# Hybrid attention block on eight cores: the streamed key/value part is reordered, and GpSimd leaves it

### What is the reference?

```python
mod = (jax.nn.silu(c) @ w_ada[l] + b_ada[l]).astype(x.dtype)[:, None, :]
sh1, sc1, gt1, sh2, sc2, gt2 = jnp.split(mod, N_MOD, axis=-1)

h = rms_norm(x, g_pre_mix[l]) * (1.0 + sc1) + sh1
proj = h @ w_in[l]
q, kc, vc, ksl, vsl, kwn, vwn, nsa_g, u, br_g = jnp.split(proj, IN_SPLITS, axis=-1)
...
x = x + gt1 * rms_norm(y, g_post_mix[l])
h = rms_norm(x, g_pre_mlp[l]) * (1.0 + sc2) + sh2
y = jnp.square(jax.nn.relu(h @ w_fc1[l])) @ w_fc2[l]
x = x + gt2 * rms_norm(y, g_post_mlp[l])
```

### What does the change do?

- `kv_lo` (eight subtractions, 128x792) moves from GpSimd to VectorE.
- The pieces of `w_ada` come in the order scale 0, then scale k+1 and shift k in each step, into eight buffers in place of four. `a_mix` of step k+1 is made before `h_lo` of step k.
- The high and low part of the shift are made per step (128x128), and the bias rows are multiplied inside the stream, into banks 6 and 7.
- The sums of squares are taken within the last step, after tile 2; the RMS row follows it.
- `c` is loaded as one row, and TensorE makes its copy for all partitions with two matmuls.
- Two steps on `h_own` move between the A tiles 3 and 4; `w1` and the first three weight buffers are loaded after the last piece has been used.

```diff
-ADA_COL = [2 * _k for _k in range(KT)] + [2 * _k + 1 for _k in range(KT)]
+ADA_COL = [0]
+for _k in range(KT):
+    ADA_COL += [2 * _k + 2, 2 * _k + 1] if _k < KT - 1 else [2 * _k + 1]
...
-        sp.dma_start(c_raw[:, :], A["c_row"].to_broadcast([P, D_MODEL])).then_inc(c_in, 16)
+        sp.dma_start(c_raw[:, :], A["c_row"]).then_inc(c_in, 16)
...
+        load_ada(0)
         for k in range(KT):
-            load_ada(k)
+            if k == KT - 1:
+                load_ada(FIRST - 1)
             sp.dma_start(xt[:, :, k, :], x_v[k]).then_inc(x_in[k], 16)
             sp.dma_start(kv_raw[:, k, :], w_kv[k]).then_inc(kv_in[k], 16)
-        for i in range(KT, FIRST):
-            load_ada(i)
+            if k < KT - 1:
+                load_ada(2 * k + 1)
+                load_ada(2 * k + 2)
...
+        sp.wait_ge(ada_done, FIRST)
         sp.dma_start(w1[:, :, :, :], A["cmp_w1"]).then_inc(cmp_in, 16)
...
-        for k in range(KT):
-            pool.wait_ge(kv_hi_s, k + 1)
-            pool.tensor_tensor(kv_lo[:, k, :], kv_raw[:, k, :], full(kv_hi[:, k, :]), ALU.subtract).then_inc(kv_lo_s, 1)
...
+        ada_column(0)
+        modulation(0)
+        for k in range(KT):
+            if k < KT - 1:
+                ada_column(2 * k + 1)
+                modulation(k + 1)
             dve.wait_ge(h_hi_s, k + 1)
             dve.scalar_tensor_tensor(out=h_lo[:, :, k, :], in0=xt[:, :, k, :], scalar=a_mix[:, k:k + 1],
                                      in1=full(h_hi[:, :, k, :]), op0=ALU.mult, op1=ALU.subtract).then_inc(h_lo_s, 1)
+            dve.wait_ge(kv_hi_s, k + 1)
+            dve.tensor_tensor(kv_lo[:, k, :], kv_raw[:, k, :], full(kv_hi[:, k, :]), ALU.subtract).then_inc(kv_lo_s, 1)
             if k:
+                shift_lo(k - 1)
                 dve.wait_ge(sq_made, k + 1)
                 if k > 1:
                     dve.wait_ge(sq_sum, k - 1)
                 dve.tensor_tensor(ssq[:, :], (sq[0] if k == 1 else ssq)[:, :], sq[k % 2][:, :], ALU.add).then_inc(sq_sum, 1)
+            ada_column(2 * k + 2 if k < KT - 1 else FIRST - 1)
+        shift_lo(KT - 1)
...
+        def bias_rows(k):
+            pe.wait_ge(shb_lo_s, k + 1)
+            for part, cols in enumerate((slice(0, KVA), slice(KVA, KV_COLS))):
+                ins = three(ps[:, 6 + part, 0:cols.stop - cols.start], shb_hi[:, k, :], shb_lo[:, k, :], kv_hi[:, k, cols],
+                            kv_lo[:, k, cols], k == 0, k == KT - 1, skip=True)
+                if k == KT - 1:
+                    ins.then_inc(bias_mm, 1)
...
+                if k == KT - 1 and t == 2:
+                    bias_rows(k - 1)
+                    bias_rows(k)
+                    pe.wait_ge(sq_sum, KT - 1)
+                    for tt in range(TT):
+                        ins = pe.matmul(ps[:, 7, SUM_AT + tt:SUM_AT + tt + 1], ssq[:, P * tt:P * (tt + 1)], ones[:, 0:1],
+                                        start=True, stop=True, skip_group_check=True)
+                    ins.then_inc(sum_mm, 1)
+            if k == 1:
+                pe.wait_ge(silu_made, 1)
+            if 1 <= k < KT - 1:
+                bias_rows(k - 1)
```

More of the change, by code:

```diff
@@ L51 @@
 POOL_LO = tuple(_n for _n in range(U_FC1, U_FC2) if (_n - U_FC1) % KT in (5, 7))
-ADA_COL = [2 * _k for _k in range(KT)] + [2 * _k + 1 for _k in range(KT)]
+ADA_COL = [0]
+for _k in range(KT):
+    ADA_COL += [2 * _k + 2, 2 * _k + 1] if _k < KT - 1 else [2 * _k + 1]
+ADA_KB = (57, 61, 65, 69, 24, 28, 32, 36)
+SUM_AT, ROW_AT = 304, 320
 PAIRS = N_HEADS // 2
@@ L176, in hybrid_block @@
     v_win = place("v_win", 52, [P, WIN_T, N_KV, P], f32r)
-    ada = [place(f"ada{i}", 57 + 4 * i, [P, D_MODEL], f32) for i in range(4)]
+    ada = [place(f"ada{i}", kb, [P, D_MODEL], f32) for i, kb in enumerate(ADA_KB)]
     sq = [place(f"sq{i}", 73 + 4 * i, [P, SEQ], f32) for i in range(2)]
-    c_raw = place("c_raw", 81, [P, D_MODEL], f32)
+    c_raw = place("c_raw", 81, [1, D_MODEL], f32)
     ssq = place("ssq", 81, [P, SEQ], f32)
-    shb_hi, shb_lo = place("shb_hi", 73, [P, KT, P], f32r), place("shb_lo", 77, [P, KT, P], f32r)
+    shb_hi, shb_lo = place("shb_hi", 44, [P, KT, P], f32r), place("shb_lo", 48, [P, KT, P], f32r)
     ms, rstd_t = place("ms", 22.5625, [P, TT], f32), place("rstd_t", 22.625, [P, TT], f32)
@@ L253, in hybrid_block @@
     x_in, kv_in = [sem(f"x_in{k}") for k in range(KT)], [sem(f"kv_in{k}") for k in range(KT)]
-    ada_in = [sem(f"ada_in{i}") for i in range(4)]
-    raw_in = [sem(f"raw_in{i}") for i in range(5)] + kv_in + x_in + ada_in
+    raw_own, ada_own = [sem(f"raw_in{i}") for i in range(5)], [sem(f"ada_in{i}") for i in range(4)]
+    ada_in = ada_own + raw_own[0:4]
+    raw_in = raw_own + kv_in + x_in + ada_own
     cmp_in, wp_in, x_own_in, out_st = (sem(n) for n in ("cmp_in", "wp_in", "x_own_in", "out_st"))
@@ L261, in hybrid_block @@
         sem(n) for n in ("sq_made", "sq_sum", "sum_mm", "ms_made", "rstd_t_made", "diag_made", "row_mm", "rstd_made"))
-    ada_done, a_made, bg_made, sh_made, shb_hi_s, shb_lo_s = (
-        sem(n) for n in ("ada_done", "a_made", "bg_made", "sh_made", "shb_hi_s", "shb_lo_s"))
+    c_mm, ada_done, a_made, bg_made, sh_made, shb_hi_s, shb_lo_s = (
+        sem(n) for n in ("c_mm", "ada_done", "a_made", "bg_made", "sh_made", "shb_hi_s", "shb_lo_s"))
     bias_mm, bias_made, kvf_made = sem("bias_mm"), sem("bias_made"), sem("kvf_made")
@@ L333, in landed @@
         j = LOAD_OF[load]
-        used = 0 if RAW_SLOT[j] < 5 else 1 if RAW_SLOT[j] < 5 + 2 * KT else FIRST // 4
+        used = 0 if RAW_SLOT[j] == 4 else 1 if 5 <= RAW_SLOT[j] < 5 + 2 * KT else FIRST // 8
         engine.wait_ge(raw_in[RAW_SLOT[j]], 16 * (RAW_USE[j] + 1 + used))
@@ L361, in load_ada @@
         def load_ada(i):
-            if i >= 4:
-                sp.wait_ge(ada_done, i - 3)
-            sp.dma_start(ada[i % 4][:, :], A["w_ada_t"][ADA_COL[i]]).then_inc(ada_in[i % 4], 16)
+            if i >= 8:
+                sp.wait_ge(ada_done, i - 7)
+            sp.dma_start(ada[i % 8][:, :], A["w_ada_t"][ADA_COL[i]]).then_inc(ada_in[i % 8], 16)
         def load_raw(j):
@@ L373, in load_raw @@
                 sp.wait_ge(unit_mm, LOADS[prev][1] + 1)
+            elif slot in S_START:
+                sp.wait_ge(ada_done, FIRST)
             elif slot in S_A:
@@ L526, in kv_split, with shift_hi @@
             act.activation(kv_hi[:, k, :], kv_raw[:, k, :], ACT.Copy).then_inc(kv_hi_s, 1)
-        act.wait_ge(c_in, 16)
-        act.activation(silu[:, :], c_raw[:, :], ACT.Tanh, scale=0.5).then_inc(silu_tanh, 1)
+        act.wait_ge(c_mm, 2)
+        act.activation(silu[:, :].rearrange("p (a w) -> p a w", a=2), ps[:, 6:8, :], ACT.Tanh, scale=0.5).then_inc(silu_tanh, 1)
+        def shift_hi(k):
+            act.wait_ge(ada_done, 2 * k + 3 if k < KT - 1 else FIRST)
+            act.activation(shb_hi[:, k, :], mod[:, 2 * k + 1:2 * k + 2].to_broadcast([P, P]), ACT.Identity,
+                           bias=b_col[:, 2 * k + 1:2 * k + 2]).then_inc(shb_hi_s, 1)
         for k in range(KT):
@@ L537, in _ @@
             kv_split(k)
[L538 to L542, removed]
+            if k:
+                shift_hi(k - 1)
+        shift_hi(KT - 1)
         for part, cols in enumerate((slice(0, KVA), slice(KVA, KV_COLS))):
             act.wait_ge(bias_mm, part + 1)
-            act.activation(bias[:, cols], ps[:, 7, 0:cols.stop - cols.start], ACT.Copy).then_inc(bias_made, 1)
+            if part:
+                act.wait_ge(ms_made, 1)
+            act.activation(bias[:, cols], ps[:, 6 + part, 0:cols.stop - cols.start], ACT.Copy).then_inc(bias_made, 1)
+        act.wait_ge(row_mm, 1)
+        act.activation(rstd[:, :], ps[:, 7, ROW_AT:ROW_AT + U_W], ACT.Copy).then_inc(rstd_made, 1)
         def values(t):
@@ L793, in ada_column @@
         def ada_column(i):
-            dve.wait_ge(ada_in[i % 4], 16 * (i // 4 + 1))
+            dve.wait_ge(ada_in[i % 8], 16 * (i // 8 + 1))
             if i:
@@ L797, in ada_column @@
             m = ADA_COL[i]
-            dve.scalar_tensor_tensor(out=junk[:, :], in0=ada[i % 4][:, :], scalar=0.5, in1=silu[:, :], op0=ALU.mult,
+            dve.scalar_tensor_tensor(out=junk[:, :], in0=ada[i % 8][:, :], scalar=0.5, in1=silu[:, :], op0=ALU.mult,
                                      op1=ALU.mult, accum_out=mod[:, m:m + 1]).then_inc(ada_done, 1)
         dve.wait_ge(silu_tanh, 1)
-        dve.scalar_tensor_tensor(out=silu[:, :], in0=silu[:, :], scalar=1.0, in1=c_raw[:, :], op0=ALU.add, op1=ALU.mult) \
-            .then_inc(silu_made, 1)
+        dve.scalar_tensor_tensor(out=silu[:, :], in0=silu[:, :], scalar=1.0,
+                                 in1=ps[:, 6:8, :].rearrange("p a w -> p (a w)"), op0=ALU.add, op1=ALU.mult).then_inc(silu_made, 1)
         dve.wait_ge(small_in, 16)
@@ L807, in _, with modulation, shift_lo @@
         dve.wait_ge(silu_made, 1)
[L808 to L812, removed]
+        dve.wait_ge(bg_made, 1)
+        def modulation(k):
+            dve.wait_ge(ada_done, max(2 * k, 1))
```

(43 more changed lines are left out.)

### What did one profiled run look like?

How to read it: one execution, slowest core, us unless ns; L and a number is a source line. 1 busy time by engine, 2 the same in 40 slices (tenths; PEclk the granted TensorE clock), 3 DMA queues, 4 the chain that set the end, 5 groups by cost and what they waited for, 6 DMA issues and landing times.

```text
span 395.1 us, 4642 instructions; the slowest of 8 cores (387.4 to 395.1 us)
## 1 busy us (share of the span) xinstructions
PE 323.6 (82%) x1582; PEld 244.1 (62%) x1582; DVE 301.5 (76%) x486; ACT 190.3 (48%) x301; POOL 77.8 (20%) x77
## 2 busy tenths in 40 slices
PE   0379679679977997999999978872497999899992
PEld 0257457457966884467776754451376777787881
DVE  1687879645997348789898986698559888898882
ACT  2534440012326146277584742354467388786761
POOL 2242422100030005700000100001056286510000
PEclk9998889959995998999999999999589699999998
DMA  6999723991029849999930468999999999999501
GB/s 173 305 297 318 252 62 112 296 328 60 2 60 331 275 165 262 318 337 317 333 136 0 118 238 257 292 310 322 297 263 367 277 313 343 272 319 330 206 0 53
DMA packets 31990, 92.01 MB, mean 233 GB/s; under 512 B 2972, under 2 KB 7772, under 8 KB 31840
## 3 DMA queue, kind: packets, MB, share of 16 engines
q1 hardware_dynamic: 31440, 90.14, 71.8%
q0 software_dynamic: 528, 1.59, 1.3%
HBM read 91.19 MB, written 0.52 MB: 232 GB/s over the span
## 4 chain that ended last, share of the span: by engine, by line
PE 30%; DVE 25%; issue 21%; ACT 9%; DMA 9%; POOL 4%; SPq 1%; POOLq 0%; DVEq 0%; ACTq 0%
PE ps L1282 6%; DVE ssq L822 5%; DMA raw<-in_w_fc 4%; DVE junk L798 4%; PE ps L1134 4%; PE ps L1135 3%; PE ps L1136 3%; ACT h_hi L536 2%; DMA xt<-in_x_t 2%; POOL w_lo L452 2%; PE ps L1248 2%; PE ps L1260 2%; DMA ada<-in_w_ada_t 2%; DVE junk L773 2%; PE ps L1245 2%
## 5 line engine op out<-in xcount | busy, mean ns | idle before, releaser
L763 DVE TENSOR_TENSOR w_lo<-raw,w_hi 128x1024 fp32r<-128x1024 f32 x64 | 90.7, 1437 | 15.3 <-ACT w_hi L522 13.1
L522 ACT ACTIVATE w_hi<-raw 128x1024 fp32r<-128x1024 f32 x72 | 75.9, 1059 | 37.1 <-PE ps L1136 29.8
L1134 PE MATMUL ps<-kv_hi,h_hi 128*128 128x512 f32 (+2 forms) x104 | 39.7, 382 | 25.6 <-POOL kv_lo L443 25.6
L1134 PEld LDWEIGHTS ps<-kv_hi,h_hi 128*128 128x128 f32 x104 | 21.1, 203 | 31.3 <-issue 28.3
L773 DVE SCALAR_TENSOR_TENSOR junk<-raw,silu 128x1024 bf16<-128x1024 f32 x32 | 39.6, 1239 | 0.6
L1135 PE MATMUL ps<-kv_lo,h_hi 128*128 128x512 f32 (+2 forms) x104 | 38.9, 374 | 0.0
L1136 PE MATMUL ps<-kv_hi,h_lo 128*128 128x512 f32 (+2 forms) x104 | 38.9, 374 | 0.0
L1282 PE MATMUL ps<-raw,h_own 128*128 128x512 f32 x64 | 32.2, 628 | 2.1 <-ACT ut L611 1.8
L1134 PE MATMUL ps<-w_hi,h_hi 128*128 128x512 f32 x64 | 28.2, 441 | 6.8 <-DVE w_lo L763 2.7
L1135 PE MATMUL ps<-w_lo,h_hi 128*128 128x512 f32 x64 | 27.1, 424 | 0.0
L1136 PE MATMUL ps<-w_hi,h_lo 128*128 128x512 f32 x64 | 26.9, 420 | 0.0
(11 more groups left out here) (259 smaller groups left out, 690.5 us busy)
## 6 DMA issues: line engine op xcount, KB each, us to landing
raw<-in_w_fc SPq DMA_DIRECT2D x64, 512.0 KB, 8.5
raw<-in_w_ada_t SPq DMA_DIRECT2D x32, 512.0 KB, 12.7
raw<-in_w_main SPq DMA_DIRECT2D x24, 512.0 KB, 13.9
ada<-in_w_ada_t SPq DMA_DIRECT2D x16, 512.0 KB, 8.7
xt<-in_x_t SPq DMA_DIRECT2D x8, 512.0 KB, 13.6
raw<-in_w_out SPq DMA_DIRECT2D x8, 512.0 KB, 10.7
kv_raw<-in_w_kv SPq DMA_DIRECT2D x8, 396.0 KB, 14.2
raw<-in_w_br_pool SPq DMA_DIRECT2D x4, 512.0 KB, 12.7
```

What stands on the lines that cost most here:

```text
L522: act.activation(w_hi[SPLIT_OF[n]][:, :], w[:, :], ACT.Copy).then_inc(unit_hi, 1)
L763: dve.tensor_tensor(w_lo[SPLIT_OF[n]][:, :], landed(dve, ("unit", n))[:, :], full(w_hi[SPLIT_OF[n]][:, :]), ALU.subtract) \
L1134: pe.matmul(dst, wh, mh, start=start, stop=False, skip_group_check=skip)
```

### What were the times without the change?

| what | before |
|---|---|
| time of the kernel, median | 394.12 us |
| the profiled execution's own time | 397.05 us |
| its span on the slowest core (4) | 395.1 us |
| VectorE busy over the span | 301.5 us (76%) |
| TensorE busy over the span | 323.6 us (82%) |
| DMA in 20 to 40 us: share, GB/s | 0.98, 296 to 324 |
| DMA in 50 to 60 us: share, GB/s | 0.28, 82 |
| DMA in 90 to 110 us: share | 0.05 and 0.01 |
| granted TensorE clock in 30 to 60 us | 0.83 to 0.85 |
| matmul 128x512 of the stream, one after another | starts 0.23 us apart at the full clock, 0.43 at half |
| POOL (rstd_t) after the sums | 1.67 us |
| last B tile read from PSUM by VectorE | 118.57 to 119.00 us |

### Did it help?

Change in run time: -4.6%.

The changed kernel takes 376.38 us (median of 4 runs, 375.43 to 377.27), the one before 394.61 us on the same chip (median of 4 runs, 394.09 to 400.43). The run of 400.43 us fell in the chip's slower state and is left out of the ratio, which is 0.9542, 95% interval 0.9504 to 0.9579: about 18 us less.

What follows compares the result with a forecast made beforehand. VectorE's loop was taken to bound the stream, then serial shift and bias work; the first tile read gains 21 us, 2.7 us is given back, and 394.1 - 19 gives 375 us. Predicted 375.5 us, range 369 to 384.

Steps and rivals of the forecast that it cites:

- The pace of the stream: Stream up to the last step: 6.3 us a step, nearly the old pace, with loads of 2 MB needing 6.2 to 6.7.
- The terms of VectorE's step: VectorE's stream loop: 6.74 less 1.22 wait and 1.7 slow sum, plus 2.45 for a piece, kv_lo and shift part.
- The stream was to begin later by a whole piece: Start of the stream: its first step comes later by one piece, 1.3 us with its read-out.
- The first tile read: After the stream ends near 62 to 64 us: first tile read at about 70 us, 21 us earlier.
- GpSimd's power (the RMS factor): Between the stream's end and the first tile read: GpSimd's power was counted at 1.67 us.
- what is given back between the first and the last tile read: Tile stretch: two h_own steps cost 2.7 us, tiles 6, 7 and B follow the RMS row; last read about 100 us.
- The gain was to reach the end whole: Behind the last tile read: waiting loads start equally early, nothing else changes, so 394.1 - 19 = 375 us.
- The way to the other side: Stream with TensorE mostly at half clock: 9.6 us a step, end 25 us later, kernel about 398 us; slower 0.04.

### Why was the prediction right?

The forecast was 375.5 us, 19 us less than before; the kernel takes 376.38 us, 18 us less.

The main cause: up to the first tile read VectorE lost waits and held-up rows, and the room was filled with the shift pieces, so that these, their split and the bias products no longer follow one another behind the stream. VectorE's waits for h_hi fell from 11.2 to 0.2 us and the six additions of squares from 17.4 to 7.3 us, while kv_lo, now on VectorE, costs 7.8 us. So a step takes one piece more and still 6.37 us in place of 6.71, and the stretch from the last h_lo to the first tile read shrank from 29.9 to 12.1 us (medians of eight cores). That is 17.8 of the 19.8 us that the first tile read gained (88.8 to 69.0 us).

What each part is worth, in the first tile read: with the bias products alone put back behind the stream 7.4 us were lost again (6.9 us on a core at the full clock), with a_mix no longer made one step ahead 5.9 us, with kv_lo put back on GpSimd 3.1 us. Where the pieces stand is not a cause by itself: with the eight shift pieces behind the stream, but each followed at once by its split, the first tile was read at 68.8 us, on a TensorE at a lower clock.

TensorE's clock is a rival cause: its mean in 20 to 50 us was 0.89 before and 1.00 after (core 1). It explains little of this part. On core 5 of the kernel before it was 1.00 in those 30 us too, the step was 6.71 us all the same, and the first tile was read at 87.3 us, against 69.2 us on core 5 of the changed kernel.

- The pace of the stream was foreseen at 6.3 us a step, nearly the old one. It came out at 6.37 us. This held, with one thing left open in it that a run closed: VectorE's terms and the loads were put at the same size, and it is the loads that bind. With 1.1 us of VectorE's work taken out of six steps the pace stayed at 6.47 us and the wait for a piece grew from 0.18 to 1.06 us.
- The terms of VectorE's step held: the wait of 1.22 us is gone, the sum of squares fell from 2.91 to 1.22 us, kv_lo takes 0.98 us (0.95 foreseen), a shift part adds 0.26 us to the next start (0.2 foreseen). With kv_lo alone on VectorE in the old kernel the step fell from 6.71 to 5.93 us, and with a_mix no longer one step ahead in the new one it rose from 6.37 to 7.42 us.
- The stream was to begin later by a whole piece, 1.3 us. Its first h_lo came only 0.6 us later (13.6 us in place of 13.0).
- The first tile read was put at 70 us, 21 us earlier than the 90.99 us of the slowest core. On that core it is at 69.67 us, 21.3 us earlier. One term was undersized: GpSimd's power (the RMS factor) took 2.71 us and not 1.67. VectorE's addition on h_own runs beside it from 65.02 to 66.37 us.
- The step that missed is what is given back between the first and the last tile read. It was to be 2.7 us for the two steps on h_own, with TensorE's tiles and B columns behind the RMS row, and the last read at about 100 us. It is at 96.9 us. From first to last read it was 27.5 us and is 27.9 us, so 0.4 us is given back. The h_own steps do cost 2.7 us, but in the old kernel the second read came 4.4 us after the first, against 2.2 us now: VectorE waited 2.12 us there for ScalarE, which stood waiting for the second part of the bias. The forecast has no term for that wait. And both engines are full in this part, not TensorE alone: on core 5 TensorE is busy for 27.0 and VectorE for 26.2 of 27 us.
- The gain was to reach the end whole, and in the profiled executions it did: 19.4 us at the last tile read and 20.4 us at the end (medians of eight cores, 392.6 to 372.2 us). The times of the kernel differ by less, 18.2 us, as the profiled execution of the kernel before was itself long: 397.05 us, where the median is 394.12. The forecast took its gain from the rows of that execution, put the last read 2 to 3 us too late, and subtracted from 394.1 us. The two offset each other, so it is partly luck that 375.5 us lies within 1 us of 376.4 us.
- The way to the other side, a dense stream on a TensorE at half clock, didn't come: the granted clock from 20 to 50 us was 1.00, with TensorE busy for 27.5 us of 30 in place of 24.0. By its own sum that side was 25 us on top of 375, so 400 us and not 398.

### What carries over to other kernels?

Look for the stretch between the end of a stream and the first use of its result, and ask which of its links could be done piece by piece: it is waiting, not busy time, that comes out, and the busy shares hardly show it. Moving work inside the stream is not the point in itself: the same pieces done one by one behind it gave the same first tile read, at a lower TensorE clock. A second engine that helps a bound engine may cost it more than the work it takes over: measure the bound engine's instructions while the helper runs. And once two limits lie within a few tenths of a microsecond (VectorE and the loads here), taking work off one of them yields nothing (1.1 us less of sums a step: 6.47 us in place of 6.37), while a wait added to it costs at once (a_mix not ahead: 7.42 us).

### What did the runs show of the hardware?

A GpSimd row can be longer because it waits. The subtraction of 128x792 took 2.2 us in the kernel before and 3.47 us where two VectorE instructions ran at its start; the power on 128x8 took 2.71 us beside a VectorE addition that had begun 0.17 us before it, and 1.67 us with VectorE idle. It matters which comes first: in the kernel before, the power took 2.60 us on core 2, where a dot product on VectorE began 0.16 us ahead of it, and 1.67 us on core 1, where the dot product began 0.08 us behind it. That dot product took its usual 1.23 us, so this small GpSimd instruction did not hold VectorE up, as the subtraction did. In the kernel before VectorE's h_lo (1.28 us) was not longer although GpSimd's row began within it; the instruction after it, the sum of squares, took the wait (2.91 us for 1.22). With kv_lo put back on GpSimd a small VectorE row was held up too: a_mix, 128x1, took 1.71 us for 0.22.

The loads ran at 319 to 324 GB/s, by core, with a DMA share of 0.99 to 1.01 from 20 to 50 us in the changed kernel, and at 316 to 320 GB/s with the sums cut. The Trainium skill, "HBM Reference", section "Specifications (TRN2)", gives about 358 GB/s for each core when both cores of a pair stream; the measured rate here stays a tenth below that, and the measurement decides.

TensorE's granted clock from 20 to 50 us was 0.85 to 0.87 on all cores with the shift pieces behind the stream, where TensorE was busy for 30.00 of 30 us, and 1.00 in the changed kernel. At 0.81 (30 to 50 us, core 1) matmuls of 512 columns start 0.26 us apart, between the 0.23 us of the upper level and the 0.43 us of the lower. The chip alone doesn't explain it: on the same chip the changed kernel with the sums cut had 1.00 on all cores from 20 to 50 us. The order alone doesn't either, as two cores of another run with the pieces behind had a mean of 0.965. What lowered it stays open.
